# Transposing attention probabilities by DMA from ScalarE's queue instead of on TensorE

### What is the reference?

```
h = rms_norm(x, norm_g) * (1 + scale) + shift        # scale, shift, gate = silu(c) @ w_ada + b_ada
q, k, v, g_attn, u, v_s, g_sgu = split(h @ w_in)
scores = q . k / 8      # window 128: each 128-query block sees its own block and the one before
probs  = softmax(concat([scores masked to the band, sink]))[..., :-1]
attn   = (probs @ v) * silu(g_attn)
sgu    = u * (tril(W) LN(v_s) + b) * silu(g_sgu)
y      = concat([attn, sgu]) @ w_out
out    = rms_norm(x + gate * y, final_g)
```

### What was edited?

After ScalarE has normalized a unit's four heads it issues four DMA transposes from its own queue, each from one head's 128x128 bf16 tile P into PTc. TensorE's transposes and their PSUM tile go. VectorE waits for the DMAs instead of for TensorE, reads PTc from SBUF, writes PTp first and then multiplies PTc in place. The row of P is padded from 132 to 144 elements.

```diff
-    P = own("P", [3, 4, 132], BF16)
+    P = own("P", [3, 4, 144], BF16)
...
-    PT = bank(6).bitcast(BF16)[:, 0:512].rearrange("p (h q) -> p h q", h=4)
...
+    d_pt = [sem("d_pt%d" % i) for i in range(3)]
...
# ScalarE, exps(i), after the normalization of unit i-1
+                    e.wait_ge(act_n, 4 * i)
+                    if i >= 3:
+                        e.wait_ge(pe_PV, i - 2)
+                    for k in range(4):
+                        e.dma_start(out=PTc[:, (i - 1) % 2, k], in_=P[:, (i - 1) % 3, k, 0:128],
+                                    transpose=True).then_inc(d_pt[(i - 1) % 3], 16)
...
                 if i >= 3:
-                    e.wait_ge(pe_T, i - 2)
+                    e.wait_ge(d_pt[i % 3], 64 * (i // 3))
                     e.wait_ge(dve_rd, i - 2)
...
# VectorE
             def split(i):
-                e.wait_ge(pe_T, i + 1)
+                e.wait_ge(d_pt[i % 3], 64 * (i // 3 + 1))
                 if i >= 2:
                     e.wait_ge(pe_PV, i - 1)
-                tt(PTc[:, i % 2], PT, mjc_b, ALU.mult).then_inc(dve_pt, 1)
-                tt(PTp[:, i % 2], PT, mjp_b, ALU.mult).then_inc(dve_pt, 1)
+                tt(PTp[:, i % 2], PTc[:, i % 2], mjp_b, ALU.mult).then_inc(dve_pt, 1)
+                e.wait_ge(dve_pt, 2 * i + 1)
+                tt(PTc[:, i % 2], PTc[:, i % 2], mjc_b, ALU.mult).then_inc(dve_pt, 1)
...
# TensorE
-            def turn(i):
-                e.wait_ge(act_n, 4 * i + 4)
-                if i >= 1:
-                    e.wait_ge(dve_pt, 2 * i)
-                for k in range(4):
-                    t = e.transpose(out=PT[:, k, :], in_=P[:, i % 3, k, 0:128], identity=ident)
-                t.then_inc(pe_T, 1)
...
-                if 0 <= s - 2 < NU:
-                    turn(s - 2)
```

More of the change, by code:

```diff
@@ L227, in build_nc @@
     pe_su, pe_xt, pe_ada, pe_mt, pe_g = sem("pe_setup"), sem("pe_xt"), sem("pe_ada"), sem("pe_modt"), sem("pe_group")
-    pe_S, pe_T, pe_PV, pe_mix, pe_sel, pe_o = sem("pe_scores"), sem("pe_ptrans"), sem("pe_pv"), sem("pe_mix"), sem("pe_gatesel"), sem("pe_out")
+    pe_S, pe_PV, pe_mix, pe_sel, pe_o = sem("pe_scores"), sem("pe_pv"), sem("pe_mix"), sem("pe_gatesel"), sem("pe_out")
     act_gr, act_h = sem("act_gaterow"), sem("act_h")
```

### Where does the old version spend its time?

How to read it: one execution, slowest core, us unless ns; L and a number is a source line. 1 busy time by engine, 2 the same in 40 slices (tenths; PEclk the granted TensorE clock), 3 DMA queues, 4 the chain that set the end, 5 groups by cost and what they waited for, 6 DMA issues and landing times.

```text
span 578.1 us, 9092 instructions; the slowest of 8 cores (568.3 to 578.1 us)
## 1 busy us (share of the span) xinstructions
PE 508.4 (88%) x2954; PEld 238.8 (41%) x2954; DVE 275.8 (48%) x521; ACT 190.6 (33%) x539; POOL 127.7 (22%) x142
## 2 busy tenths in 40 slices
PE   0335869998999997999999999999999999999992
PEld 0232433443444465444444344444444444444441
DVE  1333311455200025336455556567767756855553
ACT  0655422210000015045562433445455354122221
POOL 5111300100000003000100221220001534577772
PEclk9999779999999999699999999999999999999997
DMA  8999999999999929999996289099970970553313
GB/s 219 209 251 264 162 156 158 154 157 159 158 156 156 154 30 143 199 156 156 163 157 99 23 124 145 9 147 170 156 106 8 220 211 2 218 219 147 146 74 145
DMA packets 61568, 85.05 MB, mean 147 GB/s; under 512 B 1274, under 2 KB 57682, under 8 KB 58196
## 3 DMA queue, kind: packets, MB, share of 16 engines
q0 software_dynamic: 55728, 55.58, 69.9%
q1 hardware_dynamic: 4612, 28.33, 13.7%
q10 hardware_dynamic: 1184, 0.57, 0.6%
HBM read 131.66 MB, written 8.39 MB: 242 GB/s over the span
## 4 chain that ended last, share of the span: by engine, by line
PE 61%; DMA 17%; DVE 9%; issue 6%; ACT 3%; POOL 2%; DVEq 1%; ACTq 0%; POOLq 0%; SPq 0%
PE pp L849 59%; DMA ring<-w_ada 8%; DMA aT<-x 4%; DMA ring<-w_in 3%; DMA hTa<-ln_g 2%; ACT sb_P L547 2%; DVE tnha L598 2%; PE pp L971 1%; DVE pp L722 1%; DVE sb_nmax L730 1%; POOL hTa L444 1%; POOL aT L418 1%; DVE hTa L598 1%; DVE sb_lnst L795 1%; DVE aT L595 1%
## 5 line engine op out<-in xcount | busy, mean ns | idle before, releaser
L849 PE MATMUL pp<-hTa,ring 128*128 128x512 bf16 x768 | 180.7, 392 | 9.3 <-DMA ring<-w_in 4.2
L849 PEld LDWEIGHTS pp<-hTa,ring 128*128 128x128 bf16 x768 | 75.3, 100 | 107.5 <-issue 34.3
L849 PE MATMUL pp<-ring,aT 128*128 128x512 bf16 x512 | 113.3, 379 | 1.8 <-DVE mrow L598 1.3
L849 PEld LDWEIGHTS pp<-ring,aT 128*128 128x128 bf16 x512 | 49.1, 98 | 60.6 <-issue 4.2
L538 ACT ACTIVATE sb_P<-sb_P,sb_rden 128x128 bf16<-128x128 bf16 x128 | 40.9, 390 | 91.9 <-DVE sb_rden L737 91.9
L849 PE MATMUL pp<-ring,hTa 128*128 128x512 bf16 x256 | 57.6, 379 | 0.0
L547 ACT ACTIVATE sb_P<-pp,sb_nmax 128x129 bf16<-128x129 f32 x128 | 45.5, 370 | 29.8 <-DVE sb_nmax L730 29.8
L444 POOL TENSOR_TENSOR hTa<-hTa 128x512 f32<-128x512 f32 x31 | 50.9, 1662 | 13.3 <-DMA hTa<-x 9.1
L583 ACT ACTIVATE cacta<-hTa 128x512 bf16<-128x512 f32 x32 | 20.2, 631 | 65.1 <-POOL hTa L444 62.7
L896 PE MATMUL pp<-sb_ident,aT 128*128 128x128 bf16 x144 | 15.4, 294 | 26.9 <-DVE aT L595 25.4
L849 PEld LDWEIGHTS pp<-ring,hTa 128*128 128x128 bf16 x256 | 24.2, 98 | 31.6 <-issue 4.5
(11 more groups left out here) (136 smaller groups left out, 529.9 us busy)
## 6 DMA issues: line engine op xcount, KB each, us to landing
ring<-w_ada POOLq DMA_DIRECT2D x9, 2048.0 KB, 34.8
ring<-w_in POOLq DMA_DIRECT2D x8, 2048.0 KB, 48.1
aT<-x SPq DMA_DIRECT2D x9, 1024.0 KB, 11.6
ring<-w_out POOLq DMA_DIRECT2D x4, 2048.0 KB, 24.0
hTa<-x SPq DMA_DIRECT2D x8, 1024.0 KB, 5.3
y<-hTa SPq DMA_DIRECT2D x7, 1024.0 KB, 4.1
vn<-w_ada POOLq DMA_DIRECT2D x3, 2048.0 KB, 47.1
aT<-w_in POOLq DMA_DIRECT2D x1, 2048.0 KB, 66.3
```

The source lines that it names most:

```text
L849: return e.matmul(out, lhsT=lhs, rhs=rhs, start=start, stop=stop)
```

### What were the times without the change?

| | us |
|---|---|
| median of 3 runs | 581.12 (577.86 to 582.68) |
| profiled execution: own time | 579.67 |
| profiled execution: span of the slowest core | 578.1 (cores 568.3 to 578.1) |
| TensorE matmul busy | 508.4 (88%) |
| VectorE busy | 275.8 (48%) |
| ScalarE busy | 190.6 (33%) |
| GpSimd busy | 127.7 (22%) |
| chain that ended last | 61% TensorE, 17% DMA, 9% VectorE, 3% ScalarE |
| granted TensorE clock, mean of cores | 0.955 to 0.978 |

### What was expected?

It took TensorE as the bound between 250 and 500 us. ScalarE's loop of 7.7 us would lose 1.9 us x 20 plus about 6 us, less TensorE's time: about +33 us, giving 615 us, range 571 to 700.

### Faster or slower?

Change in run time: +22.8%.

The changed kernel takes 711.52 us (710.22 to 713.88, 4 runs) against 579.5 us (577.86 to 582.68) for the kernel before in the same comparison: ratio 1.228, 95% interval 1.2237 to 1.2322. It is slower by about 132 us, and outside the predicted range of 571 to 700.

What follows compares the result with a forecast made beforehand.

Steps and rivals of the forecast that it cites:

- ScalarE's loop: ScalarE's work per attention step: normalization, four issues, exponentials, tanh and reciprocal; predicted 7.7 us at about 0.9 us per issue.
- dense step: One of some 20 attention steps of 5.85 us; the other 12 or so lie a whole group apart.
- gap of 0.55 to 1.81 us: ScalarE's pause between normalization and exponentials, 0.55 us in one step and 1.81 us in the next, where the issues land.
- the price of an issue: Time one DMA issue holds ScalarE's queue: GpSimd's row showed 1.24 us, the prediction took about 0.9 us.
- the same sum: Stretch of 20 dense steps and the other 12 or so, less TensorE's gain; at 1.24 us roughly 80 lost against 12.8.
- the price at which the prediction's loss just cancelled its gain: At 0.6 us per issue on ScalarE, the loop is about 6.4 us and the loss only cancels the gain.
- 1.9 x 20 plus 6, less 12.8: At 0.9 us per issue: 1.9 us on 20 dense steps, about 6 us on the others, less TensorE's time back.
- The gain: TensorE gets back its four transposes per unit, 0.40 us a set, at most 12.8 us over 32 units.
- landing would mostly hide: VectorE's split comes about one step after the issue; a plain 1 MB store lands in 4.1 us.
- The other side: ScalarE issues a transpose in 0.4 us or less, four fit the gap: about 570 us; over 1% faster given 0.2.

### Why was the prediction wrong?

The main cause of the slowdown is that ScalarE's queue is held while it issues: 1.27 us for each transpose, 5.1 us per unit, in front of the exponentials that the next scores on TensorE wait for. Shown by a pair of runs: the same transposes, added to the kernel before and read by nobody, take 715.2 us when ScalarE issues them (1.224 times the kernel before) and 588.3 us when SyncE does (1.006 times). The changed kernel's ratio is 1.228.

- Direction and mechanism were right. The prediction said that ScalarE's loop would outgrow the dense step of 5.85 us because four issues land in a gap of 0.55 to 1.81 us. The trace after shows it: 8.97 us from one set of scores to the next, with 5.39 us of issues between.
- The first step that failed is the price of an issue. The prediction had one price from a row, 1.24 us for a load issued by GpSimd, worked out a loop of about 9.0 us and about 80 us of loss for it, and then went by 0.9 us, which no row supported. Measured on ScalarE: 1.27 us. At the price of that row the same sum gives about 648 us.
- That the GpSimd row fitted is luck. Nearer rows stood in the trace of before, though not on its page: five loads that ScalarE itself issued in the first 6 us held its queue for 0.41 to 1.45 us each, and the stores of SyncE took 0.33 to 0.34 us. None of them is a transpose, and they lie on both sides of 0.6 us, the price at which the prediction's loss just cancelled its gain. Two of ScalarE's (start, duration):

```profile
1.06 0.41 ACTq L453 DMA_DIRECT2D hTa<-c  x1
...
2.44 1.45 ACTq L456 DMA_DIRECT2D hTa<-ln_g  x1
```

- The step that took the time out of the range is TensorE's clock, a term that the sum put at nothing. About 648 us lies inside the range. TensorE's idle time in the attention rose by 99.2 us where that sum had 80, part of it 14.6 us for a row copy that also queued behind the issues; with 99.2 us in its place the sum gives about 668 us, still inside. On top of that the remaining matmuls took 37.8 us more, because behind such idle times the granted clock fell to 1.2 GHz (six matmuls in 2.77 us at a granted clock of 0.50, against 22 in 4.92 us at 1.00). Together 99.2 + 37.8 - 7.8 = 129.2 us, where 7.8 us is what went with the transposes.
- The prediction's own terms give 31 us, not the 33 that it states: 1.9 x 20 plus 6, less 12.8. Of the 98 us between 31 and 129.2, the price of an issue is 36 (80 less 44), further waiting 19, the clock 38 and the smaller gain 5.
- That the clock goes with the waiting shows across the runs. TensorE's idle time in the attention and its mean granted clock there are 2.2 us and 1.00 in the kernel before, 7.2 us and 0.99 with unread transposes from SyncE, 34.6 us and 0.94 with the change issued from SyncE, 79.5 us and 0.89 with the issues behind the exponentials, and 101.4 us and 0.85 in the changed kernel.
- The gain was bounded rightly and bought nothing that can be seen. The rows of TensorE's transposes add up to 12.7 us (forecast: at most 12.8), of which 7.8 us overlapped no other matmul, and they went. But TensorE was no longer what set the pace. The run that kept them, with ScalarE issuing unread copies, had the ratio 1.224 against 1.228 without them: within the intervals, no gain.
- That landing would mostly hide was right for this kernel (VectorE waited 6.0 us for it), but the runs suggest that it was so because the held queue had stretched the steps. With the issues moved to SyncE the step is tight again, VectorE waits 53.5 us for landings, TensorE 27.6 us for VectorE's split of the transposed tiles by two masks, and the kernel takes 618.2 us, still 1.057 times the kernel before. It is 30 us above the run in which the same tiles were not read.
- The other side, about 570 us if the issues fit in the gap, was not reached even with no issue on ScalarE at all. Whether issues of 0.4 us would reach it was not tried.
- Putting the issues behind the exponentials instead of in front gave 684.0 us, a ratio of 1.170 against 1.228: the order is worth about 30 us, and most of the loss stays. The wait went to the next work in ScalarE's queue (51.1 us ahead of tanh) and to the later landing (41.0 us of TensorE for the split).

The Trainium skill's page DMA: Bandwidth & Descriptors, section Rules for kernel authors, says that spreading DMAs over issuing engines brings no bandwidth and only saves sequencer issue time. The runs agree with the second half and show its weight: in this kernel that time, with what followed from it, was worth 126.9 us (715.2 against 588.3). No run here tests the first half.

### What carries over to other kernels?

A DMA issue is work for the engine whose queue it stands in, though the page counts it as idle: multiply the number of issues by a measured issue time and lay the product into that engine's loop, per step, before counting what another engine saves. Where no row has the same kind of DMA on the same queue, work it out at both ends of the rows there are (here 0.33 to 1.45 us, which by the prediction's sum span gain and loss) and do not settle between them without a reason. An engine that is 33% busy can still have no room in the loop that the bounding engine waits for. And when the bounding engine will be made to wait, price the matmuls behind those waits at its lower clock too: here that was 37.8 us.

### What did the runs show of the hardware?

- A DMA transpose of one 128x128 bf16 tile within SBUF held the issuing queue for 1.27 us on ScalarE in the changed kernel and 1.20 us on SyncE when the change was issued there (medians of 128), and up to 3.70 us in the slowest of any run (unread transposes from SyncE); a plain copy of the same tile held ScalarE for 0.62 us (median of 128).
- 128 such transposes beside the weight loads, issued from SyncE and read by nobody, cost almost nothing as traffic: 1.006 times the time of before, with 4.2 MB more moved by the DMA engines.
- The time to landing was not fixed: 2.2 us at best, with medians of 3.3 us in the changed kernel (mean DMA share 0.56 in the attention) and 6.6 us when the change was issued from SyncE, where the same weight loads fell into a shorter stretch (share 0.82). That the weight loads are the reason was not isolated.
- Behind an idle time of 3.82 us TensorE's granted clock was 0.50 (1.2 GHz): six matmuls of one shape took 2.77 us. At 1.00 (2.4 GHz), from 303.70 to 308.50, 22 of them took 4.92 us.
